# LayerNorm's mean from four sums of two chunks made by GpSimd, in place of eight copies added up by TensorE

### Which function is being tuned?

```python
def layer_norm(x, g, b):
    xf = x.astype(jnp.float32)
    mu = jnp.mean(xf, axis=-1, keepdims=True)
    var = jnp.mean(jnp.square(xf - mu), axis=-1, keepdims=True)
    y = (xf - mu) * lax.rsqrt(var + LN_EPS)
    return (y * g + b).astype(x.dtype)

def post_norm_update(x, sub_out, gate, g, b):
    return layer_norm(DN_ALPHA * x + gate * sub_out, g, b)

def conformer_conv(h, ...):
    ...
    u = jax.nn.silu(layer_norm(u, cn_g, cn_b))
    return u @ pw2_w + pw2_b
```

### What was edited?

GpSimd acts at every second `sq` only. It waits for chunks c - 1 and c, adds them in float32 and writes the sum as bf16 to one of the four ZB buffers, which are now counted by pairs. TensorE multiplies MEANW with the sum at every second `st`, so the mean is four products. The squares stay as they are: ScalarE makes eight, TensorE adds up eight.

```diff
+    PAIRS = [(x[1], x[2] // 2) for x in STEPS if x[0] == "sq" and x[2] % 2 == 1]
+    PAIR_NO = {x: n for n, x in enumerate(PAIRS)}
...
                 q.wait_ge(const_set, "meanw")
-                q.wait_ge(ln_cp, key + (c,))
-                pe.matmul(ps[:, st_banks[0], 0:tw], MEANW, ZB[no][:, 0:tw], start=c == 0, stop=c == 7)
+                if c % 2 == 1:
+                    q.wait_ge(ln_cp, key + (c // 2,))
+                    pe.matmul(ps[:, st_banks[0], 0:tw], MEANW, ZB[PAIR_NO[(key, c // 2)] % 4][:, 0:tw], start=c == 1, stop=c == 7)
                 q.wait_ge(ln_sq, key + (c,))
...
-            elif kind == "sq":
+            elif kind == "sq" and step[2] % 2 == 1:
                 _, key, c = step
-                tw, no = width(key), CHUNK_NO[(key, c)]
+                tw, no = width(key), PAIR_NO[(key, c // 2)]
+                q.wait_ge(*z_written(key, c - 1))
                 q.wait_ge(*z_written(key, c))
                 if no >= 4:
-                    q.wait_ge(ln_mm, CHUNKS[no - 4][0] + (CHUNKS[no - 4][1],))
-                pool.tensor_copy(ZB[no % 4][:, 0:tw], z_of(key, c)).then_inc(*ln_cp.on(key + (c,)))
+                    before, pair = PAIRS[no - 4]
+                    q.wait_ge(ln_mm, before + (2 * pair + 1,))
+                pool.tensor_tensor(ZB[no % 4][:, 0:tw], z_of(key, c - 1), z_of(key, c), ALU.add).then_inc(*ln_cp.on(key + (c // 2,)))
```

### Where does the old version spend its time?

One profiled execution on the slowest core, in us unless ns is written; L12 is line 12 of the kernel. 1 busy time (PEld: TensorE's weight loads), 2 busy tenths in 40 slices (PEclk: granted clock), 3 DMA queues, 4 the chain that ended last, 5 costly groups with the idle time before them and its releaser, 6 DMA issues.

```text
span 1692.6 us, 33167 instructions; the slowest of 8 cores (1678.6 to 1692.6 us)
## 1 busy us (share of the span) xinstructions
PE 1525.2 (90%) x12360; PEld 753.4 (45%) x12360; DVE 694.3 (41%) x1257; ACT 780.9 (46%) x1281; POOL 311.8 (18%) x479
## 2 busy tenths in 40 slices
PE   0869996898989999998979999999998999999995
PEld 0424342233324545645545456455444444444444
DVE  0227655343444666420242564431141645422216
ACT  0446545545451457224326274823343455842255
POOL 1017741000000434100101142400000133100001
PEclk9979997999999999999999999999999999999998
DMA  9966730225826337934143332425324253554402
GB/s 169 224 192 113 128 61 15 51 45 94 137 51 152 60 67 125 154 72 76 27 77 60 67 73 54 74 50 88 66 51 77 51 96 57 126 121 75 75 1 100
DMA packets 23738, 146.06 MB, mean 86 GB/s; under 512 B 2464, under 2 KB 5024, under 8 KB 8096
## 3 DMA queue, kind: packets, MB, share of 16 engines
q0 software_dynamic: 16560, 118.89, 39.7%
q1 hardware_dynamic: 7024, 25.07, 4.4%
HBM read 250.25 MB, written 10.49 MB: 154 GB/s over the span
## 4 chain that ended last, share of the span: by engine, by line
PE 77%; ACT 7%; issue 5%; DMA 5%; DVE 4%; POOL 0%; ACTq 0%; DVEq 0%; POOLq 0%; SPq 0%
PE ps L662 32%; PE ps L672 21%; PE ps L695 7%; PE ps L717 4%; DMA RING<-W 2%; PE ps L599 2%; DMA vP<-ARENA 2%; PE ps L618 2%; PE ps L685 2%; PE ps L683 2%; PE ps L643 2%; ACT ARENA L761 2%; ACT ps L785 1%; PE ps L645 1%; DVE ARENA L1053 1%
## 5 line engine op out<-in xcount | busy, mean ns | idle before, releaser
L662 PE MATMUL ps<-ARENA,RING 128*128 128x512 bf16 (+2 forms) x2368 | 472.7, 354 | 4.5 <-ACT ARENA L787 1.8
L662 PEld LDWEIGHTS ps<-ARENA,RING 128*128 128x128 bf16 x2368 | 228.9, 98 | 231.7 <-issue 22.3
L672 PE MATMUL ps<-HP,RING 128*128 128x512 bf16 x1024 | 241.6, 385 | 2.7 <-DVE ARENA L974 2.7
L672 PE MATMUL ps<-HS,RING 128*128 128x352 bf16 (+1 forms) x1280 | 235.9, 340 | 6.4 <-ACT ARENA L787 4.2
L785 ACT ACTIVATE ps<-ps,VEC 128x512 f32<-128x512 f32 (+1 forms) x224 | 134.6, 601 | 224.1 <-PE ps L672 222.3
L1065 POOL DMA_DIRECT2D RING<-W x111 | 60.6, 547 | 960.3 <-PE ps L662 368.7
L993 DVE SCALAR_TENSOR_TENSOR ARENA<-ps,COEF,ARENA 128x352 f32<-128x352 f32 (+2 forms) x208 | 129.0, 632 | 240.9 <-PE ps L662 240.7
L993 DVE SCALAR_TENSOR_TENSOR RP<-ps,COEF,RP 128x512 f32<-128x512 f32 x160 | 119.1, 749 | 170.0 <-PE ps L662 169.7
L672 PEld LDWEIGHTS ps<-HS,RING 128*128 128x128 bf16 x1280 | 123.1, 98 | 113.3 <-issue 14.0
L672 PEld LDWEIGHTS ps<-HP,RING 128*128 128x128 bf16 x1024 | 95.8, 99 | 126.7 <-issue 25.3
L761 ACT ACTIVATE ARENA<-ps 128x1024 bf16<-128x1024 f32 (+1 forms) x132 | 119.3, 904 | 67.2 <-PE ps L618 66.8
(11 more groups left out here) (106 smaller groups left out, 1652.8 us busy)
## 6 DMA issues: line engine op xcount, KB each, us to landing
RING<-W POOLq DMA_DIRECT2D x111, 1024.0 KB, 9.4
ARENA<-xT SPq DMA_DIRECT2D x3, 1408.0 KB, 26.9
ARENA<-xS SPq DMA_DIRECT2D x1, 4224.0 KB, 22.3
yP<-RP SPq DMA_DIRECT2D x8, 512.0 KB, 6.2
RP<-xP SPq DMA_DIRECT2D x1, 2048.0 KB, 18.1
RP<-xP POOLq DMA_DIRECT2D x1, 2048.0 KB, 49.2
ARENA<-xH SPq DMA_DIRECT2D x1, 2048.0 KB, 36.9
yS<-ARENA SPq DMA_DIRECT2D x4, 512.0 KB, 2.7
```

Source lines behind the costliest of these rows:

```text
L662: i = pe.matmul(ps[:, b, 0:tw], slot[:, kc, m % 4 * 128:(m % 4 + 1) * 128], src[:, kc, c0:c0 + tw], start=kc == 0, stop=kc == 7)
L672: i = pe.matmul(ps[:, b, 0:tw], slot[:, kc, m % 4 * 128:(m % 4 + 1) * 128], H[s][:, kc, a0:a0 + tw], start=kc == 0, stop=kc == 7)
```

### How fast was the old version?

| | |
|---|---|
| median of 3 runs | 1692.81 us |
| the profiled execution | 1694.48 us |
| its span, slowest core (core 1) | 1692.6 us |
| granted TensorE clock, mean of that core | 0.970 of full |
| busy: PE / ScalarE / VectorE / GpSimd | 90% / 46% / 41% / 18% |
| chain that ended last: PE / ScalarE / issue / DMA / VectorE / GpSimd | 77% / 7% / 5% / 5% / 4% / 0% |
| of it the two lines of `st` (L683, L685) | 2% and 2% |
| VectorE L993, 128x512: one | 749 ns |
| PE busy from 1400 to 1500 us and from 1500 to 1600 us | 99.51 and 100.00 us |
| PE busy from 1660 to 1693 us | 13.88 us |

### What was predicted before the run?

The prediction took TensorE to bound the kernel where LayerNorm's statistics are made. Of about 17.4 us of removed matmuls, less about 1 us at the end and unsized losses to ScalarE and bank waits, it took 15 us: 1678 us, between 1671 and 1687.

### What happened to the run time?

The edit saved 0.56% of the run time.

The changed kernel is faster: the ratio of its time to that of the kernel before is 0.9944, 95% interval 0.9929 to 0.9960, or about 9.5 us of 1694 (6.8 to 12.0). The profiled execution took 1680.29 us, its slowest core 1678.4 us; the mean of the eight cores' spans fell from 1685.5 to 1673.9 us, by 11.6; 1.3 us of that lie ahead of the first LayerNorm's output projection, where no matmul was taken out. (Executions in which one die's cores ran at a lower granted clock are left out of the ratio, on both sides.)

A forecast was written before the change was run, and what follows sets the result against it.

The forecast's parts named there:

- TensorE sets the pace, and the removed matmuls were on the path: Where LayerNorm's statistics are made: TensorE is 77% of the chain; the mean's 184 matmuls, 92 removed, lie on it almost everywhere.
- 17.4 us of matmuls, at 0.216 us for 512 columns: Mean's removed matmuls: 60 at 0.216 us, 24 at 0.149 and 8 at 0.108, cost proportional to columns, about 17.4 us.
- GpSimd's work stays the same and the later sum is hidden: GpSimd in LayerNorm: half the instructions, each about twice as long; sum some 0.63 us later, hidden before `st`.
- the way to a slower kernel that the prediction named: Tiles that follow each other: GpSimd's sum arrives last, about 51 us exposed less 17, giving 1727 us; chance of slower 0.06.
- Not all 17.4 us arrive; I take 15 us: Whole kernel: losses at the end, on ScalarE's stretch and in bank waits leave a 15 us gain, 1678 us.
- banks that VectorE frees: TensorE, coming earlier, will wait a little longer for banks VectorE frees; no separate size given.
- the stretch that ScalarE carries: Near 650 to 685 us ScalarE carries the chain, so not all the gain arrives; no separate size given.
- the end of the kernel: Last 33 us: PE busy only 13.88 us, VectorE's order sets the end; last two tiles' share lost, about 1 us.

### Why was the prediction right in direction and too large in size?

**TensorE sets the pace, and the removed matmuls were on the path: right, and the main cause.** The kernel is faster by 9.5 us because TensorE has 92 matmuls fewer. With GpSimd's sums kept but eight matmuls per mean again, the time went back to 1.0007 of the kernel before (0.9982 to 1.0032); with four matmuls but GpSimd's eight copies as before, of which the four of the even chunks stay unused and are missing in the mean, the gain was all there, 0.9940 (0.9915 to 0.9964).

**17.4 us of matmuls, at 0.216 us for 512 columns: right.** Wherever TensorE waits for nobody, the steps with a removed matmul are shorter by 0.216 us at 512 columns, 0.149 at 352 and 0.109 at 256, on the mean of the cores.

**GpSimd's work stays the same and the later sum is hidden: right as far as it went.** Its additions took 105.3 us against 102.8 us of copies, and TensorE waited for them 1.1 us in all. So the way to a slower kernel that the prediction named, in which the sums are the last to arrive, did not happen. What the step left out is VectorE. Its multiplication of two operands in SBUF went from 770 to 808 ns beside GpSimd's two-input additions (750 ns with the copies put back), while its subtraction from PSUM stayed at 679 ns. The Trainium skill has this on its page "SBUF — State Buffer", section "Who interferes with whom": an instruction of VectorE with two SBUF inputs contends with a GpSimd instruction that reads SBUF, and one with at most one SBUF input, outside VectorE's two-port modes, does not. The trace agrees, with those numbers. With the copies put back, the stretches in which TensorE sets the pace were shorter by another 2.7 us in the profiled executions; that is too little to show in the times. Of the 2.7 us, 2.2 lie between the samples' output projection and the first GLU: 0.6 us are a wait of TensorE for VectorE, 2.5 us with the sums and 1.9 us with copies, and the rest is about what TensorE's lower clock costs there. There the granted clock was at half its full level for 3.4 us on all eight cores of the changed kernel, on two of eight of the kernel before and on none with the copies put back. In the kernel before that cost 1.7 us: this stretch took 166.8 us on the cores with it and 165.1 us on the others.

**"Not all 17.4 us arrive; I take 15 us": the step that failed in size.** I let 2.4 us go; about 8 us went, by the times (17.4 less 9.5), so the kernel took 1683 us (0.9944 of 1692.81) and not 1678. In the four stretches outside the convolutions and the sample attention in which matmuls were taken out, 12.2 us of them, only 5.9 us arrived, mean of the cores: 1.1 of 3.5 from the samples' output projection to the first GLU, 2.3 of 3.5 between the first convolution and the second GLU, 1.5 of 2.4 behind the second convolution, 1.0 of 2.8 in the last MLP. So 6.3 us were given back, 2.7 of them because of the additions, and 3.6 even with the copies. Most of the 6.3 us is waiting: TensorE comes earlier to a chunk's squares or to a bank and stands there for ScalarE or VectorE. In these stretches its idle time, mean of the cores, rose from 16.0 to 20.2 us, and to 19.4 us with the copies put back, against 16.3 us with the eight matmuls put back; for ScalarE it went from 7.3 to 10.1 us, for VectorE from 7.1 to 8.2. The lower clock, on eight cores in place of two, is about another 1.3 us; some 0.8 us are not accounted for. I had named waits of TensorE, but for banks that VectorE frees and not for ScalarE's squares, gave them, with the stretch that ScalarE carries, 1.4 us (17.4 less 1 for the end of the kernel less 15), and did not reckon with how little slack ScalarE has beside the MLP's steps. For the last two tiles I took off 1 us; the last MLP lost 1.8 us (2.8 less 1.0).

**The convolutions and the sample attention: not in the sum.** The convolutions became 4.6 us shorter, with 3.5 us of matmuls taken out, and the sample attention's stretch 0.2 us longer, with 1.7 us taken out. Inside the convolutions stops of TensorE moved with the number of its instructions, by 5 to 6 us between the halves of the second one; the convolutions' sum differs by 1 to 2 us between kernels with the same matmuls, so the 1.1 us too much lie within that scatter. The 1.9 us missing in the sample attention's stretch were not separated, and its cores differ by 3 us within one execution of either kernel.

### What carries over to other kernels?

A matmul taken out of a busy TensorE is worth its full columns only until the next wait for another engine (here 9.5 us arrived of 17.4); before counting a sum of many small savings, look at each place for how long that engine would still let TensorE run. Work moved between forms on GpSimd can cost VectorE even where GpSimd is never late: compare VectorE's SBUF-to-SBUF rows, not only GpSimd's own, and TensorE's granted clock, stretch by stretch and core by core: 3.4 us at half the clock cost 1.7 us here, more than the 0.6 us of waiting. When instructions are removed, stops for instructions move to other places, so a gain or a loss of some microseconds in a stretch with many small instructions is not evidence on the change until a kernel with the old count has been seen.

### What was not expected of the hardware?

Where TensorE runs many small matmuls (96 of 32x512 in 1.5 us), it stopped for 1.7 to 3.6 us with no engine to wait for, behind the same matmul on all 16 cores of two kernels whose TensorE has the same number of matmuls and weight loads, and on none of the 24 cores of three kernels with another number; on the core below the stop is 3.36 us, and in the 5 us in which it began the DMA engines were 0.89 busy. The stop ends with an instruction fetch: on each of the 16 cores a packet of about 16 KB of the instruction queue had landed 1.2 to 1.6 us before TensorE went on. The Trainium skill, "Runtime: NRT & Kernel Launch", section "Instruction fetch mechanics", has fetches of 16 KiB blocks of 256 instructions and calls crossing a block mostly hidden; the block's size agrees, while here the stop was not hidden.

The stop costs more than its own length. The windows of the changed kernel, core 2 (start and end, length, busy time of PE, PEld, DVE, ACT, POOL, granted clock, DMA share, GB/s):

```profile
1175.00:1180.00 5.00, 3.43 (x125) 1.80 (x102) 0.00 (x0) 1.26 (x2) 0.00 (x0) 1.00 0.89 149
1180.00:1185.00 5.00, 2.72 (x36) 0.94 (x38) 0.00 (x0) 0.00 (x0) 0.00 (x0) 0.56 0.33 67
1185.00:1190.00 5.00, 4.84 (x107) 2.31 (x107) 0.00 (x0) 1.26 (x2) 0.00 (x0) 0.76 0.01 3
1190.00:1195.00 5.00, 4.84 (x202) 2.92 (x202) 0.00 (x0) 2.22 (x4) 0.00 (x0) 1.00 0.01 3
```

The granted clock is full before, falls to 0.56 and 0.76 of full on the mean of the two windows in and behind the stop, and is full again after; in its records it is at the lower level, 1.2 GHz in place of 2.4, for 6.8 us from 1180.6 us on. The eight matmuls of 512 columns behind the stop, of which seven are recorded, took 3.19 us there and 1.67 us before it. Over this half of the second convolution the clock was at the lower level for 5.6 us, mean of the cores, and for 6.8 us in the other kernel with the stop; in the three kernels without it, it never was.
